# Sigmoid as exp(-ln(1+exp(-x))) on ScalarE in three places of a two-layer kernel

**Trace summary.** How to read it: one execution, slowest core, us unless ns; L and a number is a source line. 1 busy time by engine, 2 the same in 40 slices (tenths; PEclk the granted TensorE clock), 3 DMA queues, 4 the chain that set the end, 5 groups by cost and what they waited for, 6 DMA issues and landing times.

```text
span 1647.0 us, 16408 instructions
## 1 busy us (share of the span) xinstructions
PE 1405.7 (85%) x6423; PEld 782.0 (47%) x6423; DVE 610.0 (37%) x913; ACT 261.9 (16%) x553; POOL 204.4 (12%) x285
## 2 busy tenths in 40 slices
PE   2999998889278788787887839999999899999998
PEld 0545455544245444444444424445445376874443
DVE  1200225623333232332332360137777365332831
ACT  2110014511000000000000031132324412111001
POOL 0000004330221111111111110000001032200000
PEclk9999999989589999999999969999999999999999
DMA  8756120002269999999999761111111100002100
GB/s 355 301 242 243 64 102 0 1 9 90 80 262 426 425 426 427 425 426 426 426 426 427 318 264 51 51 57 51 47 52 51 52 1 29 23 1 102 51 13 38
DMA packets 31061, 298.99 MB, mean 182 GB/s; under 512 B 8845, under 2 KB 9541, under 8 KB 13222
## 3 DMA queue, kind: packets, MB, share of 16 engines
q1 hardware_dynamic: 19296, 274.74, 40.5%
q0 software_dynamic: 6368, 12.81, 2.1%
q10 hardware_dynamic: 5350, 10.81, 1.8%
HBM read 294.58 MB, written 13.18 MB: 187 GB/s over the span
## 4 chain that ended last, share of the span: by engine, by line
PE 60%; DMA 20%; DVE 11%; ACT 3%; issue 3%; POOL 2%; SPq 0%; POOLq 0%; DVEq 0%; ACTq 0%
DMA ring<-in_w_up 18%; PE ps L1225 10%; PE ps L1298 10%; PE ps L1203 3%; PE ps L1562 3%; PE ps L1303 3%; PE ps L1113 3%; PE ps L1079 3%; PE ps L1397 3%; PE ps L1057 2%; DVE arena L1892 2%; POOL arena L541 2%; PE ps L1534 1%; PE ps L1348 1%; PE ps L1020 1%
## 5 line engine op out<-in xcount | busy, mean ns | idle before, releaser
L1225 PE MATMUL ps<-ring,arena 128*64 128x256 f32 x2048 | 253.7, 411 | 61.0 <-DMA ring<-in_w_up 60.1
L1225 PEld LDWEIGHTS ps<-ring,arena 128*64 128x64 f32 x2048 | 164.0, 149 | 163.1 <-issue 106.9
L1298 PE MATMUL ps<-arena,ring 128*128 128x512 f32 x512 | 222.9, 593 | 1.6 <-ACT arena L865 1.6
L1298 PEld LDWEIGHTS ps<-arena,ring 128*128 128x128 f32 x512 | 97.4, 190 | 124.0 <-issue 122.0
L1237 PE MATMUL ps<-ring,arena 128*64 128x512 f32 x512 | 116.9, 597 | 25.3 <-issue 25.3
L837 ACT ACTIVATE arena<-ps 128x256 f32<-128x256 f32 x32 | 12.3, 384 | 490.5 <-PE ps L1225 490.5
L600 POOL DMA_INDIRECT experts_results<-arena x34 | 34.3, 1008 | 383.6 <-DVE arena L1817 383.0
L1802 DVE TENSOR_SCALAR arena<-arena 128x256 f32<-128x256 f32 x32 | 9.5, 296 | 193.1 <-ACT arena L837 193.1
L1237 PEld LDWEIGHTS ps<-ring,arena 128*64 128x64 f32 x512 | 40.4, 137 | 81.2 <-issue 81.2
L1817 DVE TENSOR_TENSOR arena<-ps,arena 128x512 f32<-128x512 f32 x32 | 22.1, 692 | 122.9 <-PE ps L1237 122.9
L1892 DVE RECIPROCAL arena<-arena 128x512 f32<-128x512 f32 x20 | 67.1, 3353 | 0.7
(11 more groups left out here) (350 smaller groups left out, 1864.8 us busy)
## 6 DMA issues: line engine op xcount, KB each, us to landing
ring<-in_w_gate SPq DMA_DIRECT2D x32, 2048.0 KB, 20.9
ring<-in_w_up SPq DMA_DIRECT2D x32, 2048.0 KB, 22.5
ring<-in_w_down SPq DMA_DIRECT2D x32, 2048.0 KB, 22.4
ring<-in_w_in SPq DMA_DIRECT2D x16, 2048.0 KB, 7.9
ring<-in_w_ada SPq DMA_DIRECT2D x12, 2048.0 KB, 15.8
ring<-in_w_out SPq DMA_DIRECT2D x4, 2048.0 KB, 8.2
arena<-experts_results POOLq DMA_DIRECT2D x4, 1024.0 KB, 8.1
arena<-in_x ACTq DMA_DIRECT2D x2, 1024.0 KB, 23.0
```

The source lines that it names most:

```text
L1225: mm = pe.matmul(ps[64 * c:64 * c + 64, b, 0:256], xeT[:, u, k % 4, 64 * (k // 4):64 * (k // 4) + 64], w[:, k, 256 * c:256 * c + 256], sta ...
L1298: mm = pe.matmul(bank(b), w[:, k, c * P:(c + 1) * P], h3T[:, k, :], start=k == 0, stop=k == KD - 1)
```

**Starting point.**

| what | value |
|---|---|
| time, median of 3 runs | 1647.96 us (1646.91 to 1649.83) |
| the profiled execution's own time | 1648.69 us |
| its span in the trace | 1647.0 us |
| TensorE busy | 1405.7 us (85%) |
| VectorE busy | 610.0 us (37%) |
| ScalarE busy | 261.9 us (16%) |
| GpSimd busy | 204.4 us (12%) |
| TensorE busy in 490 to 980 us (experts) | 380.66 of 490 us, DMA 407 GB/s |
| TensorE busy in 1030 to 1260 us (heads and fills) | 223.70 of 230 us |
| table loads of ScalarE in the whole run | 1 |

**Reference program.**

```python
# first layer, each expert's block of rows
y = (jax.nn.silu(xb @ w_gate[e]) * (xb @ w_up[e])) @ w_down[e]

# second layer
proj = h @ w_in
sb_qkv, sb_gate, gdn_qkv, gdn_gate, gdn_a, gdn_b, merge_sb, merge_gdn = jnp.split(proj, points, axis=-1)
o_sb = merge_heads(stick_breaking_attention(q_sb, k_sb, v_sb)) * jax.nn.silu(sb_gate)
gdn_qkv = jax.nn.silu(causal_depthwise_conv(gdn_qkv, conv_w))
o_g = gated_delta_rule_chunked(q_g, k_g, v_g, g, beta)
o_g = merge_heads(rms_norm_2(o_g, gdn_norm_w)) * jax.nn.silu(gdn_gate)
merged = jax.nn.sigmoid(merge_sb) * (o_sb @ w_branch_sb) + jax.nn.sigmoid(merge_gdn) * (o_g @ w_branch_gdn)
y = merged @ w_out
return x + rms_norm_2(y, post_w)
```

**Patch.** The sigmoid 1 / (1 + exp(-x)) of the experts, of the fills and of the second merge gate is formed by three ScalarE activations in a row, Exp, Ln with a bias of 1, and Exp with a scale of -1. VectorE's add of 1 and its reciprocal are left out there; its products stay. In the second merge gate ScalarE writes the result to the buffer that VectorE then multiplies in place, so its wait for two blocks back is now on the sum (`merged`) and not on the product (`merge_out`).

```diff
--- before.py
+++ after.py
@@ -829,17 +829,25 @@
             act.dma_start(alog[0:4], a["a_log_2"].rearrange("o h -> h o")).then_inc(sem("columns_in"), 16)
             act.dma_start(gnw, a["gdn_norm_w_2"].rearrange("o d -> d o")).then_inc(sem("columns_in"), 16)
 
+            def expert_gate(n):
+
+                nc.scalar.activation(ge[:, 0, :], bank(2, 256), ACT.Exp, scale=-1.0).then_inc(sem("gate_steps"), 1)
+                act.wait_ge(sem("gate_steps"), 2 * n + 1)
+                nc.scalar.activation(ge[:, 1, :], ge[:, 0, :], ACT.Ln, bias=ONES[:, 0:1]).then_inc(sem("gate_steps"), 1)
+                act.wait_ge(sem("gate_steps"), 2 * n + 2)
+                nc.scalar.activation(ge[:, 2, :], ge[:, 1, :], ACT.Exp, scale=-1.0).then_inc(sem("gate_exp"), 1)
+
             for name in ("ye", "more_ye", "more_done"):
                 act.sem_inc(sem(name), 1)
             with act.Fori(0, NEXP // 2) as i:
                 for u in range(2):
                     act.wait_ge(sem("blocks_used"), 6 * i + (B_MOE + 3 * u + 1))
-                    nc.scalar.activation(ge[:, 0, :], bank(2, 256), ACT.Exp, scale=-1.0).then_inc(sem("gate_exp"), 1)
+                    expert_gate(2 * i + u)
             more = act.value_load(flag[0:1, 0:1], min_val=0, max_val=1)
             with act.If(more > 0):
                 with act.Fori(0, (ROUNDS - 1) * NEXP) as n:
                     act.wait_ge(sem("more_gate"), n + 1)
-                    nc.scalar.activation(ge[:, 0, :], bank(2, 256), ACT.Exp, scale=-1.0).then_inc(sem("gate_exp"), 1)
+                    expert_gate(n + NEXP)
 
             for kind, q in NORMS:
                 ready, sums, logs, out_ = ("x2", ss, lnss, rstd) if kind == "final" else ("x3", ss3, ln3, rs3)
@@ -913,7 +921,10 @@
                     src = gdn[f // 4 - 1][:, f % 4, :]
                 if f >= 2:
                     act.wait_ge(sem("silu_done"), f - 1)
-                nc.scalar.activation(cv[:, f % 2, :], src, ACT.Exp, scale=-1.0).then_inc(sem("silu_exp"), 1)
+                x_ = cv[:, f % 2, :]
+                act_link(act, nc.scalar.activation(x_, src, ACT.Exp, scale=-1.0))
+                act_link(act, nc.scalar.activation(x_, x_, ACT.Ln, bias=ONES[:, 0:1]))
+                nc.scalar.activation(x_, x_, ACT.Exp, scale=-1.0).then_inc(sem("silu_exp"), 1)
 
             for what, n in STICK_PLAN:
                 if what == "z":
@@ -992,9 +1003,12 @@
                     act.wait_ge(sem("merge_mm"), n + 1 - (n + 1) // 4)
                 else:
                     act.wait_ge(sem("blocks_used"), B_SECOND + (9, 11, 12, 13)[n // 4])
-                if n >= 2:
-                    act.wait_ge(sem("merge_out"), n - 1)
-                nc.scalar.activation(sig[:, n % 2, 0, :], bank(2 * (f % 4)), ACT.Exp, scale=-1.0).then_inc(sem("merge_exp"), 1)
+                if n >= KD + 2:
+                    act.wait_ge(sem("merged"), n - KD - 1)
+                s0, s1 = sig[:, n % 2, 0, :], sig[:, n % 2, 1, :]
+                act_link(act, nc.scalar.activation(s0, bank(2 * (f % 4)), ACT.Exp, scale=-1.0))
+                act_link(act, nc.scalar.activation(s0, s0, ACT.Ln, bias=ONES[:, 0:1]))
+                nc.scalar.activation(s1, s0, ACT.Exp, scale=-1.0).then_inc(sem("merge_exp"), 1)
             act.wait_ge(sem("merged"), KD)
             for q in range(NT):
                 act.wait_ge(sem("y2_mm"), q + 1)
@@ -1799,12 +1813,8 @@
 
             def hidden(u, chain):
 
-                nc.vector.tensor_scalar(ge[:, 1, :], ge[:, 0, :], 1.0, None, ALU.add).then_inc(sem("silu_steps"), 1)
+                nc.vector.tensor_tensor(ge[:, 3, :], ge[:, 2, :], bank(2, 256), ALU.mult).then_inc(sem("silu_steps"), 1)
                 dve.wait_ge(sem("silu_steps"), chain + 1)
-                nc.vector.reciprocal(ge[:, 2, :], ge[:, 1, :]).then_inc(sem("silu_steps"), 1)
-                dve.wait_ge(sem("silu_steps"), chain + 2)
-                nc.vector.tensor_tensor(ge[:, 3, :], ge[:, 2, :], bank(2, 256), ALU.mult).then_inc(sem("silu_steps"), 1)
-                dve.wait_ge(sem("silu_steps"), chain + 3)
 
             def hidden_out(u):
                 nc.vector.tensor_tensor(he[:, u, :], ge[:, 3, :], bank(3, 256), ALU.mult).then_inc(sem("hidden"), 1)
@@ -1824,7 +1834,7 @@
             with dve.Fori(0, NEXP // 2) as i:
                 for u in range(2):
                     dve.wait_ge(sem("gate_exp"), 2 * i + (u + 1))
-                    hidden(u, 6 * i + 3 * u)
+                    hidden(u, 2 * i + u)
                     dve.wait_ge(sem("blocks_used"), 6 * i + (B_MOE + 3 * u + 2))
                     hidden_out(u)
                     dve.wait_ge(sem("xg_turned"), 2 * i + (u + 2))
@@ -1840,7 +1850,7 @@
                     dve.wait_ge(sem("xg_turned"), n + (NEXP + 2))
                     rows_out(0)
                     dve.wait_ge(sem("gate_exp"), n + (NEXP + 1))
-                    hidden(0, 3 * n + 3 * NEXP)
+                    hidden(0, n + NEXP)
                     dve.wait_ge(sem("more_up"), n + 1)
                     hidden_out(0)
                     dve.wait_ge(sem("hidden_turned"), n + (NEXP + 1))
@@ -1888,8 +1898,6 @@
 
                 dve.wait_ge(sem("silu_exp"), f + 1)
                 x_ = cv[:, f % 2, :]
-                link(nc.vector.tensor_scalar(x_, x_, 1.0, None, ALU.add))
-                link(nc.vector.reciprocal(x_, x_))
                 if f < 4:
                     tt(osb[:, f, :], bank(5 + f % 3), x_, ALU.mult).then_inc(sem("fill_out"), 1)
                     dve.wait_ge(sem("fill_out"), f + 1)
@@ -2081,9 +2089,7 @@
             for n in range(KD, 2 * KD):
                 f = n % KD
                 dve.wait_ge(sem("merge_exp"), n + 1)
-                s0, s1 = sig[:, n % 2, 0, :], sig[:, n % 2, 1, :]
-                link(nc.vector.tensor_scalar(s1, s0, 1.0, None, ALU.add))
-                link(nc.vector.reciprocal(s1, s1))
+                s1 = sig[:, n % 2, 1, :]
                 if f < KD - 1:
                     dve.wait_ge(sem("branch_mm"), n)
                 else:
```

**Outcome.** The edit saved 0.75% of the run time.

With the change the kernel takes 1638.28 us (median of 6 runs, 1632.55 to 1641.16), against 1648.41 us of the kernel before (6 runs, 1646.91 to 1653.02). The ratio is 0.9925 with a 95% interval of 0.9907 to 0.9942, so about 12.4 us are gone (1648.41 x 0.0075). This ratio is worked out from the single runs and is not the quotient of the two medians, which lie 10.1 us apart. The prediction had 7 us. The profiled execution took 1640.76 us, its span is 1639.0 us.

What follows compares the result with a forecast made beforehand. The prediction took TensorE or its streams to bound the kernel wherever the change acts. Gains of 3 us (heads), 3 us (last fill) and 1 us (last gate) sum to 7 us: 1641.0 us, range 1636.5 to 1645.5.

Steps and rivals of the forecast that it cites:

- only what TensorE waits for can come back: Heads and fills: TensorE is busy 223.70 of 230 us, so of VectorE's twenty 3.35 us reciprocals only TensorE's waits are recoverable.
- 3 us in the heads: Heads and fills: of TensorE's 5.2 us wait in front of the suffix sums, 3 us were counted as gained.
- 3 us at the last fill: Last fill: the first merge piece's 3.0 us wait for a SiLU goes, as ScalarE's three steps end while attention runs.
- 1 us at the last gate: Last gate: of the 2.6 us in front of the output product two VectorE products remain, so 1 us goes.
- The fill that the prediction took as its example: Fill with matmuls ended at 1151.15: ScalarE gets the block at 1157.24, could begin at about 1154.5 without add and reciprocal.
- The experts gave nothing: Experts: TensorE waits 60.1 us for the stream of up weights, so a shorter sigmoid is worth 0 us.
- The rival: Eight heads: if VectorE's lateness doesn't delay z, ScalarE's extra 1.3 us each costs 10 us, giving 1654 us; chance of slower 0.04.

**Why the prediction was too small.**

**The main cause.** The change gained about 12.4 us (ratio 0.9925, interval 0.9907 to 0.9942) because VectorE no longer spends 0.42 + 3.35 us on add and reciprocal of each of the second layer's 20 SiLU blocks, the "fills" (projections that end in a SiLU) between the attention heads. With that piece of the change alone the kernel took 1635.22 us, ratio 0.9924; with everything but that piece 1648.91 us, ratio 1.0004. VectorE ran late in the stage of heads and fills, and TensorE waited for it. Three stages became shorter, by 14.7 us in the profiled execution: the heads with the fills by 7.2 us, the norms and merge pieces behind them by 6.6 us, the last gate by 0.9 us. The waits of TensorE that went in them are 7.3 us: from 5.7 to 2.3 us in the heads (ahead of suffix sums and attend), 3.0 us ahead of the first merge piece, 0.9 us ahead of the output product. The other 7.4 us came from TensorE's clock.

**What failed: "only what TensorE waits for can come back".** The prediction's sum counted waits alone, 3 us in the heads, 3 us at the last fill and 1 us at the last gate, and let the matmuls take what they took before; TensorE's own busy time was a term of nothing. It isn't: before, the granted clock fell between its two levels in three stretches, each behind waits of TensorE (1.71, 0.90 and 0.79 us in a row, then 3.05 us, then 2.62 us). Fourteen records of one head's suffix sums took 6.72 us there and not 4.00, eight of a merge piece 5.31 us and not 3.60. After, the clock is 1.00 through both stages, and TensorE's busy time for the same instructions is 3.9 us less in the heads (204.74 to 200.89) and 3.5 us less in the norms (24.63 to 21.08). The heads therefore gave 7.2 us and not 3, the norms 6.6 and not 3. The trace of the kernel before holds this: its granted clock is 0.60, 0.69 and 0.73 in the mean right behind these waits. The Trainium skill, "TensorE: Matmul & The Clock Gate", section "What's actually happening", says that the array's clock has two states, 1.2 and 2.4 GHz, and that how busy the engine has been recently decides between them; this trace agrees in that the granted clock was 0.50 from 1218 to 1222 us, behind the three waits, and 1.00 from 1226 to 1289 us.

**At two of the three places it is shown that the waits cause the fall.** With three products that nobody reads put into the 3.05 us wait of the kernel before, the merge piece started as late as before and took 3.67 us and not 5.31. With four put into the waits of one head, its last fourteen records took 3.99 us and not 6.72. At the third place, behind the wait of 2.62 us, it is not shown. That fall cost about 1.7 us: with the change in place but for the twelve fills that have a convolution, the norms took 26.5 us with it, against 24.8 us with the whole change.

**The two halves don't come apart freely.** With that head's waits filled, the heads took 209.0 us and not 210.4: of some 2.7 us that the clock gave back there, about 1.1 us turned into later waits (0.58 and 0.48 us), since VectorE was as late as ever. The 7.2 us needed VectorE early as well.

**The waits were sized well.** Expected were 3, 3 and 1 us; measured 3.4, 3.0 and 0.9. The fill that the prediction took as its example bears out the mechanism: VectorE started its convolution 0.27 us after the fill's matmuls where it had been 2.8 us late, and ScalarE paid for it with two more steps (0.63 + 0.72 + 0.63 us and not 0.63). But the head behind that fill waited only 0.6 us less; one other head gave 2.3 us of the 3.4, and all of the heads' fall of the clock lay in it. With add and reciprocal put back for the twelve fills that have a convolution, the heads took 210.1 us again, with the lower clock; so the heads' gain comes from these twelve.

**That the median lies in the forecast range is luck.** 1638.28 us is inside 1636.5 to 1645.5 us, but the named stages gave 14.7 us, twice the 7 us counted, and the stages ahead of the heads took 6.8 us more in the profiled execution, which hid a part of that.

**The experts gave nothing, as said.** TensorE's wait for the stream of up weights was 60.1 us before and 62.3 after, and from first to last gate product the experts took 480.2 us before, 481.2 with the whole change, 480.2 with the experts' code of before and new fills, 479.4 with the reverse.

**The rival didn't come true.** It said that ScalarE's 1.3 us more per fill lands in front of the heads' scores (1654 us). TensorE waited for ScalarE ahead of the scores once, 0.7 us, before and after alike. No other table had to be loaded either: the profile after has one table load of 1283 ns in the whole run, as before. The Trainium skill, "ScalarE: Activation LUTs", section "Table sets: the hidden batching unit", has exp and ln together in one set; the trace agrees.

**What stays open.** Why the stages ahead of the heads took 6.8 us more in the profiled execution, 2.7 of them in projections that ran at a clock of 0.97 and not 1.00, was not tried. With the fills alone the same stages took 1.2 us less than before, and with everything but the fills the heads began at 1073.7 us (1074.1 before), so neither piece of the change does it by itself; the whole change's six runs spread over 8.6 us (1632.55 to 1641.16), and the profiled one is near the top. Nor is it known why the wait of 2.62 us in the norms, which all kernels have, was followed by a fall of the clock in the kernel before and in four variants, and by none with the whole change and with the fills alone. In the five the clock had already fallen once in the heads or the norms, in the two it had not; whether that is the reason was not tried.

**What to carry to other kernels.**

A wait of a TensorE that is otherwise busy costs its own length and, at times, as much again in the work behind it: look up the granted clock right behind each wait before sizing what its removal is worth. An engine that is busy for two thirds of a stage (VectorE, 140 of 210 us) can still be the late one, if its work comes in a fixed order between two others; what shows it is that it starts late after its input, not its busy share. Filling such waits with products that nobody reads kept the clock up but brought no release forward: in one head it gave back 1.4 us, where making VectorE early gave 7.2 us in the stage.

**What the runs showed of the hardware.**

Three waits of TensorE of 1.71, 0.90 and 0.79 us with 1.4 us of matmuls between them, in a stage in which it was busy for 97% of the time, were followed by a granted clock of 0.60 over 8 us; three of 0.38, 0.79 and 0.58 us in another head of the same trace were not, and the clock stayed at 1.00. A wait of 2.62 us was followed by a fall in five traces and by none in two. A reciprocal of 128x512 f32 on VectorE took 3.35 us, the add beside it 0.42 us, while ScalarE's Exp, Ln and Exp of the same block took 0.60 to 0.63, 0.72 and 0.63 us.
